# VectorE scales x and makes the low parts in the first stage, in a new order of channel tiles

**Profiler page.** One profiled execution on the slowest core, in us unless ns is written; L12 is line 12 of the kernel. 1 busy time (PEld: TensorE's weight loads), 2 busy tenths in 40 slices (PEclk: granted clock), 3 DMA queues, 4 the chain that ended last, 5 costly groups with the idle time before them and its releaser, 6 DMA issues. The chain is left out here.

```text
span 2783.9 us, 61226 instructions; the slowest of 8 cores (2762.8 to 2783.9 us)
## 1 busy us (share of the span) xinstructions
PE 2371.8 (85%) x27526; PEld 1988.8 (71%) x27526; DVE 1346.6 (48%) x2377; ACT 620.8 (22%) x1068; POOL 502.6 (18%) x409
## 2 busy tenths in 40 slices
PE   5375999999874999999999986999697859999997
PEld 2255999999873888888888886999697824444443
DVE  5673777787533556455555652100111854444443
ACT  2122121122333534444443420000100100000001
POOL 0841000000001422322332220000000022232321
PEclk9687999999996999999999987999897979999998
DMA  9454666666553011011101005689585559999995
GB/s 305 162 185 151 219 252 251 242 237 250 198 171 86 33 47 45 6 46 47 30 20 47 6 7 179 231 279 295 183 295 187 182 196 339 341 338 337 338 339 197
DMA packets 108755, 507.93 MB, mean 182 GB/s; under 512 B 21200, under 2 KB 34768, under 8 KB 60624
## 3 DMA queue, kind: packets, MB, share of 16 engines
q1 hardware_dynamic: 77872, 317.76, 34.1%
q0 software_dynamic: 23040, 167.78, 17.6%
q10 hardware_dynamic: 7584, 18.48, 1.8%
HBM read 482.49 MB, written 21.50 MB: 181 GB/s over the span
## 5 line engine op out<-in xcount | busy, mean ns | idle before, releaser
L130 PE MATMUL kvr_ps<-h_hi,kvr_w_hi 128*128 128x320 f32 (+1 forms) x1280 | 309.0, 306 | 47.9 <-DVE kvr_w_lo L119 47.6
L2135 DVE CUSTOM_DVE_ANT_0 e_prod<-e_u,e_h_ps 128x1024 f32<-128x1024 f32 x160 | 195.4, 1221 | 278.6 <-DMA e_u<-in_u_tab,e_ids 264.8
L130 PE MATMUL kvr_ps<-h_lo,kvr_w_hi 128*128 128x320 f32 (+1 forms) x1280 | 305.5, 304 | 0.0
L130 PE MATMUL kvr_ps<-h_hi,kvr_w_lo 128*128 128x320 f32 (+1 forms) x1280 | 305.5, 304 | 0.0
L142 DVE CUSTOM_DVE_ANT_0 kvr_prod<-kvr_ada,cond_rows 128x2048 f32<-128x2048 f32 x128 | 292.8, 2287 | 2.2
L2066 PE MATMUL e_o_ps<-e_v,e_act 128*80 128x512 f32 x640 | 288.2, 593 | 0.2 <-DVE e_act L2126 0.2
L130 PEld LDWEIGHTS kvr_ps<-h_hi,kvr_w_hi 128*128 128x128 f32 x1280 | 221.7, 190 | 55.8 <-DVE kvr_w_lo L119 31.4
L1195 POOL TENSOR_TENSOR r_m_l<-r_m,r_masks 128x768 f32<-128x768 f32 x80 | 156.1, 1955 | 437.3 <-PE r_bank L794 205.5
L130 PEld LDWEIGHTS kvr_ps<-h_lo,kvr_w_hi 128*128 128x128 f32 x1280 | 222.5, 190 | 0.0
L130 PEld LDWEIGHTS kvr_ps<-h_hi,kvr_w_lo 128*128 128x128 f32 x1280 | 222.2, 190 | 0.0
L119 DVE TENSOR_TENSOR kvr_w_lo<-kvr_w_raw,kvr_w_hi 128x1024 fp32r<-128x1024 f32 x96 | 117.3, 1223 | 203.7 <-ACT kvr_w_hi L115 203.6
(11 more groups left out here) (338 smaller groups left out, 4112.8 us busy)
## 6 DMA issues: line engine op xcount, KB each, us to landing
own_w<-in_w_own SPq DMA_DIRECT2D x114, 1024.0 KB, 5.6
kvr_ada<-in_w_ada_rows SPq DMA_DIRECT2D x64, 1024.0 KB, 6.5
kvr_w_raw<-in_w_kvr SPq DMA_DIRECT2D x96, 512.0 KB, 7.2
fr_rows<-in_w_ada_rows SPq DMA_DIRECT2D x20, 1024.0 KB, 9.4
s_kv<-kvr_out ACTq DMA_DIRECT2D x32, 416.0 KB, 2.4
r_kv<-s_kv SPq DMA_DIRECT2D x32, 416.0 KB, 4.4
fr_ada<-in_w_ada_early SPq DMA_DIRECT2D x12, 1024.0 KB, 12.5
x_in<-in_x SPq DMA_DIRECT2D x16, 320.0 KB, 13.9
```

Of the source, the lines that this page charges most:

```text
L130: last = pe.matmul(out[:, bank, 0:t1 - t0], w, x[:, slot * UK + k, t0:t1], start=(slot == 0 and k == 0 and n == 0), stop=(slot == 1 and k ...
L2135: dve.tensor_tensor_reduce(prod[:], u[:, t % SLOTS, half * HALF_D:(half + 1) * HALF_D], h_ps[:, half, :], 1.0, 0.0, ALU.mult, ALU.add, sco ...
```

**Old kernel.**

| what | before |
| --- | --- |
| median of 3 runs | 2778.66 us |
| the profiled execution: its time | 2785.67 us |
| the profiled execution: span of the slowest core | 2783.9 us |
| spans of the 8 cores | 2762.8 to 2783.9 us |
| mean granted TensorE clock | 0.928 to 0.933 |
| busy over the span: PE, VectorE, ScalarE, GpSimd | 2371.8, 1346.6, 620.8, 502.6 us |
| last `low` product starts | 228.15 us |
| first low part of the weights in `project` starts | 249.65 us |
| loads of `front`: fr_rows, fr_ada, x_in | 20 x 1024, 12 x 1024, 16 x 320 KB |

**Task.**

```python
def _rmsnorm(x, g):
    xf = x.astype(jnp.float32)
    y = xf * lax.rsqrt(jnp.mean(xf * xf, axis=-1, keepdims=True) + RMS_EPS)
    return (y * g.astype(jnp.float32)).astype(x.dtype)

# (shift, scale, gate) = silu(c) @ w_ada + b_ada, for the context (c_ctx) and for the latents (c)
mod_ctx = (jax.nn.silu(c_ctx) @ w_ada[l] + b_ada[l])[None, None, :]
mod_lat = (jax.nn.silu(c) @ w_ada[l] + b_ada[l])[:, None, :]
sh1, sc1, gt1, sh2, sc2, gt2 = jnp.split(mod, 6, axis=-1)
h = _rmsnorm(x, norm1_g) * (1 + sc1) + sh1
(u_b, u_c, u_x, r, k, v, wd_f, wd_b, ad_f, ad_b, gd, gate_a, gate_b) = jnp.split(h @ w_in, cuts, axis=-1)
```

**Patch.** VectorE instead of GpSimd multiplies x by the reciprocal root and makes `h_lo`; both stand tile by tile between the row tiles in VectorE's order, and GpSimd keeps only the low parts of the weights. The channel tiles are worked on in the order 12 to 15, 0 to 11 (`SEQUENCE`), in `modulate`, `low` and the loads w. Row tiles follow that order. x is loaded ahead of all parts but one and ahead of the weights w; TensorE sums all squares before `part(1)`.

```diff
--- before.py
+++ after.py
@@ -152,10 +152,12 @@
     LOW_FUNCS = (((0, P, ACT.Tanh),), ((0, 64, ACT.Tanh), (64, 64, ACT.Copy)), ((0, P, ACT.Copy),))
     LOW_STORES = (2, 0)
     LOW_PLACES = ((0, 0, 96, 0, 0), (0, 96, 32, 1, 0), (1, 0, 64, 1, 32), (1, 64, 64, 2, 0), (2, 0, 32, 2, 64), (2, 32, 96, 3, 0))
-    ROWS = [*range(KT, KT + MOD_PE), *(m for k in range(MOD_PE, KT) for m in (k, KT + k))]
-    CHUNK_AT = {5: 0, 10: 1, 14: 2}
-    ORDER = ("r0 p0 x0 p1 r1 x1 p2 x2 r2 p3 x3 r3 w0 r4 p4 r5 w1 r6 p5 r7 p6 r8 p7 r9 w2 r10 p8 r11 p9 w3 r12 p10 r13 p11 w4 "
-             "r14 r15 w5 r16 r17 w6 r18 r19 w7").split()
+    CHUNK_BEHIND = (13, 2, 6)
+    SEQUENCE = [*range(MOD_PE, KT), *range(MOD_PE)]
+    POSITION = {k: n for n, k in enumerate(SEQUENCE)}
+    ROWS = [*(m for k in range(MOD_PE, KT) for m in (KT + k, k)), *range(KT, KT + MOD_PE)]
+    ORDER = ("r0 x0 r1 x1 p0 x2 r2 x3 w0 r3 p1 r4 w1 r5 p2 r6 p3 r7 r8 w2 p4 r9 p5 r10 w3 p6 r11 p7 r12 w4 r13 p8 r14 w5 p9 r15 "
+             "p10 r16 w6 p11 r17 r18 w7 r19").split()
     with ExitStack() as ctx:
         sb = lambda name, *shape, dt=F32: ctx.enter_context(nc.sbuf_tensor("fr_" + name, [P, *shape], dt))
         sem = lambda name: nc.alloc_semaphore("fr_" + name)
@@ -213,7 +215,7 @@
                 if kind == "w":
                     if n >= W_SLOTS:
                         sync.wait_ge(w_lo_done, n - W_SLOTS + 1)
-                    sync.dma_start(w_raw[:, n % W_SLOTS], by_pair[n // 4, n % 4]).then_inc(w_loaded[n % W_SLOTS], 16)
+                    sync.dma_start(w_raw[:, n % W_SLOTS], by_pair[SEQUENCE[2 * n] // 8, SEQUENCE[2 * n] // 2 % 4]).then_inc(w_loaded[n % W_SLOTS], 16)
 
         @block.tensor
         def _(pe):
@@ -244,33 +246,48 @@
 
             def low(k):
 
-                u, j = divmod(k, 2)
-                if k == 0:
+                n_k = POSITION[k]
+                u, j = divmod(n_k, 2)
+                if n_k == 0:
                     pe.wait_ge(rooted, 1)
                 if j == 0:
                     pe.wait_ge(w_lo_done, u + 1)
-                pe.wait_ge(lo_done, k + 1)
+                pe.wait_ge(lo_done, n_k + 1)
                 for t in range(LOW_TILES):
                     wh, wl = (w[:, u % W_SLOTS, j, t * P:(t + 1) * P] for w in (w_hi, w_lo))
                     for n, (w, v) in enumerate(((wh, h_hi), (wh, h_lo), (wl, h_hi))):
                         for a in range(2):
                             last = pe.matmul(low_ps[:, 2 * t + a, 0:HALF], w, v[:, k, a * HALF:(a + 1) * HALF],
-                                             start=(k == 0 and n == 0), stop=(k == KT - 1 and n == 2))
+                                             start=(n_k == 0 and n == 0), stop=(n_k == KT - 1 and n == 2))
                 last.then_inc(used, 1)
 
             pe.wait_ge(cond_done, 1)
             pe.wait_ge(small_loaded, 16 * SMALL)
+            for k in range(8):
+                square_sum(k)
+            part(0)
+            for k in range(8, KT):
+                square_sum(k)
+            part(1)
+            low(12)
+            part(2)
+            low(13)
+            part(3)
+            turn(0)
+            low(14)
+            low(15)
             for n in range(4):
-                part(n)
-                for k in range(4 * n, 4 * n + 4):
-                    square_sum(k)
-            turn(0)
-            for c in range(1, N_CHUNKS):
-                for s in range(PARTS):
-                    part(PARTS * c + s)
-                    low(PARTS * (c - 1) + s)
-                turn(c)
-            for k in range(PARTS * (N_CHUNKS - 1), KT):
+                part(4 + n)
+                if n < 3:
+                    low(n)
+            turn(1)
+            low(3)
+            for n in range(4):
+                part(8 + n)
+                if n < 3:
+                    low(4 + n)
+            turn(2)
+            for k in range(7, MOD_PE):
                 low(k)
 
         @block.scalar
@@ -292,17 +309,18 @@
                 act.activation(packed(w_hi, u), raw_of(u), ACT.Copy).then_inc(w_hi_done, 1)
 
             def modulate(k):
-                act.wait_ge(scaled, k + 1)
-                act.wait_ge(amp_done, k + 1)
+                n = POSITION[k]
+                act.wait_ge(scaled, n + 1)
+                act.wait_ge(amp_done, n + 1)
                 act.wait_ge(*((chunk_added, k // TILES + 1) if k < MOD_PE else (shift_done, k - MOD_PE + 1)))
-                if k >= 2:
-                    act.wait_ge(lo_done, k - 1)
+                if n >= 2:
+                    act.wait_ge(lo_done, n - 1)
                 for col, t0, t1 in GROUPS:
-                    last = act.activation(h[:, k % 2, t0:t1], x[:, k, t0:t1], ACT.Identity, scale=amp[:, k, col:col + 1],
+                    last = act.activation(h[:, n % 2, t0:t1], x[:, k, t0:t1], ACT.Identity, scale=amp[:, k, col:col + 1],
                                           bias=mod[:, k, col:col + 1])
                 last.then_inc(affine, 1)
-                act.wait_ge(affine, k + 1)
-                act.activation(h_hi[:, k, :], h[:, k % 2, :], ACT.Copy).then_inc(hi_done, 1)
+                act.wait_ge(affine, n + 1)
+                act.activation(h_hi[:, k, :], h[:, n % 2, :], ACT.Copy).then_inc(hi_done, 1)
 
             for k in range(KT):
                 act.wait_ge(x_loaded[k // 4], 16 * 4)
@@ -311,15 +329,14 @@
                 act.activation(sq[:, k % 2, :], x[:, k, :], ACT.Square).then_inc(squared, 1)
             act.wait_ge(summed, KT)
             act.activation(halves(rstd[:]), low_ps[:, 0:2, 0:HALF], ACT.Sqrt, scale=1.0 / D, bias=eps[:, 0:1]).then_inc(rooted, 1)
-            copy_chunk(0)
-            for k in range(KT):
-                if k in (0, 1):
-                    split_weights(k)
-                elif k % 2 == 0:
-                    split_weights(k // 2 + 1) if k // 2 + 1 < N_W else None
-                if k in (4, 8):
-                    copy_chunk(k // 4)
+            for n, k in enumerate(SEQUENCE):
+                if n in (0, 1):
+                    split_weights(n)
+                elif n % 2 == 0 and n // 2 + 1 < N_W:
+                    split_weights(n // 2 + 1)
                 modulate(k)
+                if k in CHUNK_BEHIND:
+                    copy_chunk(CHUNK_BEHIND.index(k))
             act.wait_ge(used, KT)
             act.wait_ge(zeroed, 2)
             for n in range(N_LOW):
@@ -351,22 +368,8 @@
                 pool.tensor_tensor(packed(w_lo, u), raw_of(u), packed(w_hi, u).bitcast(F32), ALU.subtract
                                    ).then_inc(w_lo_done, 1)
 
-            def scale(k):
-                pool.tensor_tensor(x[:, k, :], x[:, k, :], rstd[:], ALU.mult).then_inc(scaled, 1)
-
-            def split(k):
-                pool.wait_ge(hi_done, k + 1)
-                pool.tensor_tensor(h_lo[:, k, :], h[:, k % 2, :], h_hi[:, k, :].bitcast(F32), ALU.subtract).then_inc(lo_done, 1)
-
-            pool.wait_ge(rstd_done, 1)
-            for k in range(KT):
-                scale(k)
-            for k in range(KT):
-                if k in (0, 1):
-                    split_weights(k)
-                elif k % 2 == 0:
-                    split_weights(k // 2 + 1) if k // 2 + 1 < N_W else None
-                split(k)
+            for u in range(N_W):
+                split_weights(u)
 
         @block.vector
         def _(dve):
@@ -384,26 +387,75 @@
             dve.tensor_tensor(gb[:], gb[:], g[:], ALU.mult).then_inc(gain_done, 1)
             dve.wait_ge(gain_done, 2)
             dve.wait_ge(cond_done, 2)
-            n_shift = 0
-            for n, m in enumerate(ROWS):
+
+            def tile(m):
+                n = ROWS.index(m)
                 dve.wait_ge(row_loaded[n % ROW_SLOTS], 16 * (n // ROW_SLOTS + 1))
                 mod_tile(dve, m, rows[:, n % ROW_SLOTS, :], cond_rows, mod, prod[:], tile_done, 2 * n)
                 dve.wait_ge(tile_done, 2 * (n + 1))
-                if m >= KT:
-                    k = m - KT
-                    dve.scalar_tensor_tensor(amp[:, k, :], mod[:, m, :], g[:, k:k + 1], gb[:, k:k + 1].to_broadcast((P, 2)),
-                                             ALU.mult, ALU.add).then_inc(amp_done, 1)
-                else:
-                    dve.tensor_scalar(mod[:, m, :], mod[:, m, :], bias[:, m:m + 1], None, ALU.add).then_inc(shift_done, 1)
-                if n == 3:
-                    dve.wait_ge(rooted, 1)
-                    dve.reciprocal(rstd[:], rstd[:]).then_inc(rstd_done, 1)
-                if n in CHUNK_AT:
-                    c = CHUNK_AT[n]
-                    tiles = slice(TILES * c, TILES * (c + 1))
-                    dve.wait_ge(turned, c + 1)
-                    dve.tensor_tensor(mod[:, tiles, :], turned_ps[:, 2 * TILES * c:2 * TILES * (c + 1)].rearrange("p (m g) -> p m g", g=2),
-                                      bias[:, tiles, None].to_broadcast((P, TILES, 2)), ALU.add).then_inc(chunk_added, 1)
+
+            def scale_tile(k):
```

(61 more changed lines are left out.)

**Estimate beforehand.** It took GpSimd's block of scales to bound the first stage; 59 + 85 + 26 + 5 = 175 us put TensorE done at about 178 against 228.6, a 50 us gain less 3, hence 2732 us, range 2718 to 2750.

**Effect.** Run time went down by 0.89%.

The kernel after takes 2756.57 us (median of five runs) against 2779.29 us for the kernel before, timed with it. The ratio is 0.9911, 95% interval 0.9893 to 0.9928: about 25 us faster. (Both medians contain runs in which the cores of a die had a lower granted clock; the ratio leaves those out.) The forecast was 2732 us, so the direction held and the size did not.

What follows compares the result with a forecast made beforehand.

Steps and rivals of the forecast that it cites:

- The block of scales as the limit: First stage: GpSimd scales all 16 tiles of x, about 3.1 us each, from 65.5 to nearly 116 us, before any low part.
- VectorE's passes: First stage: 32 passes of 640 columns added to VectorE, about 0.8 us each, 26 us in all.
- 85 us for the sixteen row tiles: VectorE after the reciprocal: sixteen row tiles left, each two products of 2.29 us, two reads and the gain, about 5.3 us.
- The reciprocal's end at 59 us: First stage, VectorE: reciprocal ends at 59 us, not 65.5; x loads earlier, but r1 still waits for the conditioning rows.
- 5 for waits: First stage: 5 us for waits in the sum of VectorE's work.
- the sum for VectorE's queue: First stage: 59 + 85 + 26 + 5 = 175 us; the last projection tile adds about 3.5, TensorE done at about 178.
- its way to end slower: VectorE's single queue: waits stand behind each other, nothing overlaps, the added 26 us lie on top: 2805 us; chance of slower 0.03.
- the 47 that were forecast: Whole kernel: a gain of 50 us, less 3 for TensorE at a lower clock, gives 47 us.
- Transfers: First stage: transfers are not the limit; about 46 MB at 332 GB/s need 139 us, below the 175 us sum.
- The rest of the kernel: Behind the first stage: 22 us to the next stage's first products in both kernels, nothing behind it changes.
- The 3 us taken off for TensorE at its lower clock: Whole kernel: 3 us subtracted from the 50 us gain for TensorE at its lower clock.

**Why the prediction was wrong in size.**

**The block of scales as the limit: right, and it is the main cause of the gain (about 25 us by the ratio of 0.9911).** The forecast said that the stage hung on GpSimd, which scaled all 16 tiles of x before the first low part at 115.9 us. In the kernel before, with only those scales spread tile by tile on GpSimd, the first product of the next stage (in what follows, the end of the stage) came 21.8 us earlier in the mean of the cores, against 29.3 us for the whole change, and the mean core's span fell by 22.3 us. What the forecast did not separate is that this needs neither VectorE nor the new order of channels. The rest of the gain is not split between the engine, the order and the earlier loads of x. In the new order the engine counts for more: with GpSimd doing the same passes tile by tile in that order, the stage ended only 8.8 us earlier than before the change.

**VectorE's passes: priced right.** The forecast gave each of the 32 passes over 640 columns that VectorE takes over about 0.8 us, from a subtraction of 1,024 columns; they took 0.82 us. The 26 us that they add to VectorE's queue are paid by what GpSimd no longer blocks: over the whole span VectorE is busy 1344.7 us against 1346.6 before. With the passes on GpSimd, tile by tile in the kernel before, VectorE's 32 products after the reciprocal took 93.9 us on core 0; in the kernel after 74.7 us. The forecast's 85 us for the sixteen row tiles left behind the reciprocal stands a little above what the kernel after took on core 0 (74.7 us of products, and 4.5 of gains, the small operations that turn their sums into a tile's factors).

**The reciprocal's end at 59 us: a miss of 5 us.** The forecast expected it 6.5 us earlier than before, because x is loaded earlier. It ended at 63.6 us in the mean of the cores (start 59.5, 4.15 us long), 0.9 us earlier than before. On core 0 the root was ready at 54.6 us, but VectorE had waited 5.0 us for its fourth row tile, which stands ahead of the reciprocal in its queue, and was at that tile's products until 59.7 us. With the loads, products and copies of the stage's start put back as before the change, VectorE waited 4.4 us more for rows, the reciprocal came 4.4 us later still and the stage ended 1.9 us later.

**"5 for waits": the step that failed.** In the sum for VectorE's queue the forecast put 5 us for all waits. VectorE stood 23.1 us in the mean of the cores, 26.8 us on the slowest, for hi parts alone (ScalarE's rounded parts of a tile, from which VectorE makes the low part): 18 to 22 us above the term. The forecast named this very thing as its way to end slower (every wait stands behind the others in one queue) and then gave it 5 us in the sum. It looked at VectorE's queue and not at ScalarE's: there the copies of chunk sums and the rounding of weights wait for TensorE and for loads, ahead of modulations that could run. With both moved back in ScalarE's queue (the rounding behind its modulation, the copies behind the next tile's) the hi-part waits fell to 1.4 us, the stage ended at 205.2 instead of 218.1 us (forecast: about 200), and the ratio became 0.9846, 43 us below the kernel before, near the 47 that were forecast; the mean core's span lies 41.4 us below. That is the main cause of the shortfall, and it is shown by an edit that changes nothing but places in one queue.

**The sum against the slowest core.** The forecast had VectorE done with its last low part at 175 us; on core 0 it was done at 195.1 us. Of these 20 us the reciprocal's end gave 5.0 and the waits 21.8, while the row tiles and passes together took 104.3 instead of 111 us, 6.7 less: the last is a miss the other way, and it hid a part of the waits. The last tile of the narrow projections then took 5.0 instead of 3.5 us.

**Rivals for the shortfall.** Transfers: the two moves in ScalarE's queue, with every load in its old place, shortened the stage by 12.9 us, so the loads did not set its length. Load on VectorE: with its 13 us of scales left out the stage gained 4.9 us, the mean core's span 3.3 us, and the waits grew by 7.0, while the hi-part waits all but vanished with the whole load in place. Neither is the main cause. Why 21.8 us of hi-part waits taken away shorten the stage by only 12.9 shows in the same profiles: VectorE's products, passes and gains behind the reciprocal took 112.1 instead of 106.6 us in the mean of the cores, and 2.3 us were new waits for TensorE's shifts. GpSimd's passes over the weights grew too: their medians on the eight cores were 1.81 to 1.99 us, and 2.13 to 3.14 with the two moves. Both fit that the two engines met more often once VectorE no longer stood still.

**The rest of the kernel: right.** The stage behind starts 20.0 us after the last narrow product (before 21.5), and the time moved by about as much as the stage: 24.7 us by the ratio and 32 to 33 us of the mean core's span for 29.3 us of stage, and 42.9 for 42.2 with the weights' rounding and the copies moved. The 3 us taken off for TensorE at its lower clock do not show: its mean granted clock over the span was 0.930 to 0.940 on the cores, before 0.928 to 0.933.

**What to carry to other kernels.**

When passes move into an engine's queue and every tile then goes round several engines, price the waits by walking each queue on the circle, not only the one that gets the work: ask of each item whether it waits for something later than what the item behind it needs, and put it behind. A block of work for all tiles ahead of the first use is often the cost itself; try it tile by tile on the engine where it is before it is moved to another.

**What the runs showed of the hardware.**

GpSimd and VectorE took turns instead of sharing. The kernel after, core 0 (timeline):

```profile
67.67 1.81 POOL L368 TENSOR_TENSOR fr_w_lo<-fr_w_raw,fr_w_hi 128x768 fp32r<-128x768 f32 x1 [10.15 <-ACT fr_w_hi L309]
...
67.84 3.79 DVE L142 CUSTOM_DVE_ANT_0 fr_prod<-fr_rows,cond_rows 128x2048 f32<-128x2048 f32 x1
```

The product starts 0.17 us into GpSimd's pass and takes 3.79 us, where 2.29 is its median: 1.5 us more, about what was left of the pass. The other way round GpSimd's pass over 640 columns takes 1.53 us at the shortest and 3.6 us in the median beside VectorE's products (the kernel before with its scales spread tile by tile), 2.1 us more, near the length of one product. The Trainium skill (SBUF — State Buffer, SBUF: two separate sides) describes this as a port pair held by one of the two for a whole instruction, "not a bandwidth split"; the durations agree. By the GPSIMD Engine Reference of the Trainium skill (Engine selection) GpSimd is about 2 times slower in two-input passes: here 1.53 against 0.82 us, 1.9 times, when it is alone, and 4.4 times beside the products.
